# A transformer layer on eight cores: value tiles 13 and 10 in the ring, out tiles 6 and 7 in the yt buffer, norm_ffn's row later

### What does this kernel compute?

```
D_MODEL = 2048; SEQ = 256; N_HEADS_A = N_HEADS_B = 8; HEAD_DIM = 128
hn = rms_norm(h, norm_mix[i])
proj = hn @ w_in[i]          # queries, keys, values of both groups, and the indexer's
out_a = chunked_relpos_attention(qa, ka, va, rel_bias[i])
out_b = dsa_attention(qb, kb, vb, qi, ki, wi)       # top-64 keys by an indexer
h = h + jnp.concatenate([out_a, out_b], axis=-1) @ w_out[i]
h = h + peer_ffn(rms_norm(h, norm_ffn[i]), peer_query[i], peer_sub_keys[i], peer_u[i], peer_v[i])
#   peer_ffn: 8 heads pick 16 experts each; rows of u and v are gathered
gate = jax.nn.sigmoid(rms_norm(h, norm_ple[i]) @ ple_gate[i])
h = h + gate * (p[i] @ ple_proj[i])
```

### What was edited?

Out tiles 6 and 7 leave the ring for the `yt` buffer, once values 0 to 7 have been read. Value tile 12 stays in `stage`. Value tiles 13 and 10 load into the ring. The `later` buffer takes values 14, 11 and 15 and out tiles 8, 9 and 10 (before: values 13, 10, 14, 11, 15 and out 8). The load of norm_ffn's row stands ahead of out tile 12 rather than 9, and its four matmuls stand behind the out projection rather than ahead of it.

```diff
-BESIDE = [("v", t) for t in (12, 13, 10, 14, 11, 15)] + [("out", 8)] + LATE
+IN_YT = [("out", 6), ("out", 7)]
+IN_STAGE = [("v", 12)]
+IN_LATER = [("v", 14), ("v", 11), ("v", 15), ("out", 8), ("out", 9), ("out", 10)]
+BESIDE = IN_YT + IN_STAGE + IN_LATER + LATE
...
-    areas = [cut(stage, 2 * D, D)] + [cut(later, j * D, D) for j in range(6)] + [cut(ytreg, j * D, D) for j in range(2)]
+    areas = [cut(ytreg, j * D, D) for j in range(2)] + [cut(stage, 2 * D, D)] + [cut(later, j * D, D) for j in range(6)]
+    areas += [cut(ytreg, j * D, D) for j in range(2)]
...
-                if (kind, k) == ("out", 9):
+                if (kind, k) == ("out", 12):
                     sp.wait_ge(s_mm, 2)
                     load("gainf", GAINF, d["gainf"])
...
-                if (kind, k) == ("v", 12):
+                if (kind, k) == IN_YT[0]:
+                    sp.wait_ge(tile_used, used(("v", 7)))
+                if (kind, k) == IN_STAGE[0]:
                     sp.wait_ge(score_mm, 1)
-                if (kind, k) == ("v", 13):
+                if (kind, k) == IN_LATER[0]:
                     sp.wait_ge(part_used, PARTS * len(SPLIT))
...
+            pe.wait_ge(mix_ready, 2)
+            for k in range(8, KC):
+                output(k)
+
             pe.wait_ge(loaded["gainf"], 16)
             pe.wait_ge(ones_ready, 1)
             for b in range(B4):
                 ins = mm(blocks(7, b), ONEROW[0:1, :], GAINF[:, BW * b:BW * (b + 1)], start=True, stop=True)
             ins.then_inc(gainf_mm, 1)
-            pe.wait_ge(mix_ready, 2)
-            for k in range(8, KC):
-                output(k)
```

### What did one profiled run look like?

One profiled execution on the slowest core, in us unless ns is written; L12 is line 12 of the kernel. 1 busy time (PEld: TensorE's weight loads), 2 busy tenths in 40 slices (PEclk: granted clock), 3 DMA queues, 4 the chain that ended last, 5 costly groups with the idle time before them and its releaser, 6 DMA issues.

```text
span 562.8 us, 7205 instructions; the slowest of 8 cores (556.4 to 562.8 us)
## 1 busy us (share of the span) xinstructions
PE 338.1 (60%) x2642; PEld 201.3 (36%) x2642; DVE 173.4 (31%) x296; ACT 86.4 (15%) x186; POOL 207.9 (37%) x149
## 2 busy tenths in 40 slices
PE   2799998869999998985556000000000665666594
PEld 2777767649889874841002000000000000000120
DVE  0900511140322742101000787777675000000101
ACT  2623234223323322100011000000001000000001
POOL 0874656506214640000000168989474332310000
PEclk9899999998999998997675555555555655555586
DMA  7999999999979979999999999999999999999994
GB/s 228 349 332 345 340 337 308 329 333 342 342 242 323 342 251 295 342 342 344 342 350 318 336 346 342 346 335 331 323 345 334 345 341 348 317 340 338 338 339 172
DMA packets 27348, 182.82 MB, mean 325 GB/s; under 512 B 3313, under 2 KB 3857, under 8 KB 6321
## 3 DMA queue, kind: packets, MB, share of 16 engines
q1 hardware_dynamic: 17810, 114.97, 60.7%
q0 software_dynamic: 9216, 67.11, 35.1%
q10 hardware_dynamic: 288, 0.27, 0.2%
HBM read 182.09 MB, written 0.26 MB: 324 GB/s over the span
## 4 chain that ended last, share of the span: by engine, by line
DMA 49%; PE 29%; DVE 7%; issue 5%; POOL 5%; ACT 2%; SPq 1%; DVEq 0%; POOLq 0%; ACTq 0%
DMA later<-in_v,expert_index 15%; DMA later<-in_u,expert_index 10%; DMA ring<-in_w_query 9%; DMA ring<-in_w_k 8%; PE bank L1005 5%; DMA later<-in_w_proj 5%; PE bank L948 3%; PE bank L944 3%; PE bank L885 3%; PE bank L945 3%; PE bank L1029 3%; POOL later L370 2%; DMA ring<-in_w_ki 1%; POOL stage L370 1%; DVE later L847 1%
## 5 line engine op out<-in xcount | busy, mean ns | idle before, releaser
L1176 PE MATMUL bank<-later,work 128*32 128x512 f32 x160 | 37.3, 1027 | 148.6 <-DVE work L852 127.2
L393 POOL TENSOR_TENSOR w_lo<-ring,w_hi 128x512 fp32r<-128x512 f32 (+1 forms) x68 | 87.7, 1310 | 80.3 <-ACT w_hi L427 79.1
L885 PE MATMUL bank<-ring,own_t 128*32 128x512 f32 x448 | 64.8, 697 | 19.2 <-DMA ring<-in_w_query 15.3
L944 PE MATMUL bank<-x_hi,w_hi 128*128 128x256 f32 x256 | 66.3, 291 | 8.4 <-ACT w_hi L427 8.4
L1176 PEld LDWEIGHTS bank<-later,work 128*32 128x32 f32 x160 | 4.8, 140 | 179.7 <-issue 179.7
L370 POOL DMA_INDIRECT later<-in_u,expert_index x20 | 40.2, 2012 | 76.1 <-DVE expert_index L836 64.0
L945 PE MATMUL bank<-x_lo,w_hi 128*128 128x256 f32 x256 | 64.8, 285 | 0.0
L944 PEld LDWEIGHTS bank<-x_hi,w_hi 128*128 128x128 f32 x256 | 49.4, 193 | 11.2 <-issue 11.0
L427 ACT ACTIVATE w_hi<-ring 128x512 fp32r<-128x512 f32 (+1 forms) x68 | 38.5, 611 | 90.3 <-DMA ring<-in_w_k 59.8
L847 DVE SCALAR_TENSOR_TENSOR later<-later,work 128x2048 f32<-128x2048 f32 x20 | 45.8, 2292 | 14.4 <-DMA later<-in_u,expert_index 14.2
L945 PEld LDWEIGHTS bank<-x_lo,w_hi 128*128 128x128 f32 x256 | 49.5, 193 | 0.1
(11 more groups left out here) (205 smaller groups left out, 346.0 us busy)
## 6 DMA issues: line engine op xcount, KB each, us to landing
ring<-in_w_k SPq DMA_DIRECT2D x16, 1024.0 KB, 22.8
ring<-in_w_q SPq DMA_DIRECT2D x16, 1024.0 KB, 24.2
ring<-in_w_query SPq DMA_DIRECT2D x16, 1024.0 KB, 26.9
ring<-in_w_out SPq DMA_DIRECT2D x15, 1024.0 KB, 19.0
ring<-in_w_v SPq DMA_DIRECT2D x10, 1024.0 KB, 21.8
ring<-in_w_gate SPq DMA_DIRECT2D x9, 1024.0 KB, 28.7
ring<-in_w_idx SPq DMA_DIRECT2D x16, 520.0 KB, 16.9
later<-in_w_v SPq DMA_DIRECT2D x5, 1024.0 KB, 13.8
```

What stands on the lines that cost most here:

```text
L393: nc.gpsimd.tensor_tensor(WL[:, u, 0:n], w, WH[:, u, 0:n].bitcast(F32), ALU.subtract).then_inc(lo_ready, 1)
L885: ins = mm(blocks(bank, b), lhsT, w[:, BW * b:BW * (b + 1)], start=first, stop=last)
L944: mm(dst, WH[:, u, c], XH[:, k, :], start=k == 0, stop=False)
L1176: ins = mm(blocks(PEERBANK, b), DG[:, g, :], PICKED[pick_slot(n)][:, BW * b:BW * (b + 1)], start=g == 0, stop=g == PICKS - 1)
```

### How fast was the old version?

| | |
|---|---|
| median of 3 runs | 568.35 us (565.87 to 568.85) |
| profiled execution | 564.43 us |
| its span, slowest of 8 cores | 562.8 us (556.4 to 562.8) |
| PE busy | 338.1 us (60%) |
| POOL busy | 207.9 us (37%) |
| DVE busy | 173.4 us (31%) |
| DMA | 182.82 MB, mean 325 GB/s |
| chain that ended last | DMA 49%, PE 29%, DVE 7% |

### What happened to the run time?

Run time went down by 1.0%.

| | before | after |
|---|---|---|
| median | 567.08 us (5 runs) | 562.01 us (5 runs, 561.47 to 562.20) |
| ratio, with its 95% interval | | 0.9896 (0.9876 to 0.9916) |
| profiled execution, span of its slowest core | 564.43 us, 562.8 us | 562.14 us, 560.5 us |
| DMA | 182.82 MB, mean 325 GB/s | 182.82 MB, mean 326 GB/s |

The kernel became faster by 5.1 us by the medians, and by 5.9 us by the ratio (0.0104 x 567.08; its interval is 4.8 to 7.0 us).

What follows compares the result with a forecast made beforehand. The prediction took the kernel to be bound by its DMA engines where the change acts and after it. 568.35 us less 4.5 us for the filled hole gave 563.8 us, with a range of 561.5 to 567.2 us.

Steps and rivals of the forecast that it cites:

- main term: At SyncE's 10.7 us wait for the last key part: filling the hole of idle DMA time gains 4.5 us.
- mechanism: Two more 1.05 MB tiles, issued ahead of the wait for the last key part, keep the DMA engines supplied.
- no later wait takes the gain back: After the hole: queries 2 to 4 replace value tiles, read before the out projection, so queries, routing and gathers move forward.
- two tiles outlast the hole: At the wait for the last key part: two tiles last 6.1 us at 346 GB/s, longer than the hole.
- norm_ffn's row shows neither a cost nor a gain: Behind the out projection: four matmuls, about 1 us, stand beside the sum of squares, in a stretch the backlog covers.
- the size of the hole: In 200 to 215 us: 4.35 us by idle share; 4.7 us by bytes missing in 205 to 215; 4.5 us taken.
- The way to a slower kernel: Queries' start sets the pace: the hole returns as idle DMA ahead of the gathers, late matmuls add 1 us; about 569.5 us.

### Why was the prediction wrong in the size of its main term, though its mechanism held?

**The main cause is the filled hole in the DMA stream, as forecast.** The kernel before let its DMA queue run dry while SyncE waited 10.7 us for the last key part. Over 195 to 225 us the DMA engines were idle for 4.7 us in the mean of the 8 cores, and after the change for 0.7 us, at 335.5 GB/s against 275.2. The change took the time from 567.08 to 562.01 us. The changed kernel with only the issue of value tiles 13 and 10 put back behind that wait took 564.80 us, beside 564.75 us for the kernel before timed with it. With one tile moved ahead of the wait instead of two it took 562.64 us, and with two and norm_ffn's row in its old place 559.52 us.

**That no later wait takes the gain back was right.** The forecast expected the queries, the routing and the gathers all to move forward by the hole. Counted on each core from its first load behind the wait for the last key part to the end of its span, the mean of the 8 cores is 354.8 us before and 349.6 us after. It is 354.8 us with the two tiles held back, 354.3 us with norm_ffn's row moved alone, 351.8 us with one tile moved and 349.3 us with both tiles moved and the row left in place. From the same start, the first gather comes after 113.6 us before and after 109.2 us in the changed kernel. So 4.4 us have passed through the queries and the routing, and 5.1 us (354.76 - 349.64) are there at the end. One detail of the forecast was wrong without weight for the time: it had queries 2 to 4 follow value tiles in place of out tiles, but query 2 takes the slot of value tile 9 in both kernels, and only queries 3 and 4 changed.

**The wait itself did not have to shrink.** It is 10.7 us on all cores before, and after the change 10.7 us on four cores and 11.7 to 12.0 us on the four that ran at a lower clock. The Trainium skill, DMA: Bandwidth & Descriptors (Anatomy of one DMA), says that a semaphore wait happens in the sequencer that issues, while the DMA engines only consume their queues. The traces agree: once two more tiles were queued, the engines were busy for 0.95 of the time or more from 200 to 210 us, around the end of that wait, on five of the changed kernel's cores, and on all eight with the row in its old place. On the other three the share fell as low as 0.81. The forecast that two tiles outlast the hole therefore held nearly: 0.7 us of idle time is left in the mean of the 8 cores, and 0.2 us with the row in its old place.

**norm_ffn's row shows neither a cost nor a gain, as forecast.** The forecast had its load and its four matmuls, moved behind the out projection, change nothing. With both tiles moved and the row left in its old place the kernel took 559.52 us beside 564.75 us for the kernel before (ratio 0.9885), and with the row moved alone 566.20 us (1.0010; the interval, 0.9968 to 1.0053, does not exclude 1 us either way). The four matmuls moved into time in which TensorE waited for ScalarE's squares; that wait fell from 1.77 to 0.68 us.

**The step that failed is the size of the hole.** The forecast took 4.5 us for it, between 4.35 us by the idle share of 200 to 215 us and 4.7 us by the missing bytes of 205 to 215 us. Measured were 5.1 us by the medians and 5.9 us by the ratio, whose interval (4.8 to 7.0 us) leaves the 4.5 out. Left out was the restart, from the same core of the kernel before:

```profile
215.00:220.00 5.00, 3.29 (x28) 0.82 (x20) 2.63 (x9) 2.02 (x6) 0.00 (x0) 0.95 0.98 298
220.00:225.00 5.00, 5.00 (x20) 3.94 (x17) 0.00 (x0) 0.86 (x3) 0.00 (x0) 0.71 1.02 321
225.00:230.00 5.00, 5.00 (x66) 4.28 (x68) 1.75 (x4) 0.84 (x2) 0.00 (x0) 1.00 1.00 349
```

The last two columns are the DMA share and GB/s. Against 346 GB/s the first two stretches lack 48 x 5 + 25 x 5 = 365 KB, or 1.1 us, though the engines count as busy. With them the same core's hole is 4.7 + 1.1 = 5.8 us. Not all of the 1.1 us goes with the hole: with both tiles moved and the row in its old place the same stretches ran at 344 and 328 GB/s, which puts some 0.8 us on the restart and the hole at 5.5 us. By the mean rate of all 8 cores, (335.5 - 275.2) x 30 us = 1.81 MB, or 5.2 us at 346 GB/s. All of these lie within what was measured.

**The forecast of 563.8 us against 562.0.** It was 568.35 less 4.5 us. The kernel before had a median of 568.35 us when the sum was made and 567.08 us over the 5 runs of the comparison. That makes 1.3 us of the 1.8 us between them; the mis-sized term makes the rest.

**The way to a slower kernel did not occur.** It supposed that the start of the queries sets the pace, so that the hole's time comes back as idle DMA ahead of the gathers, about 569.5 us in all. On all 8 cores the DMA share was 0.99 to 1.00 in 270 to 320 us, in both kernels.

### What carries over to other kernels?

In a kernel bound by a DMA stream issued in order, look for a stretch with a low DMA share and ask which wait of the issuing engine it stands behind. The wait need not be shortened: put as many tiles ahead of it as last through it, by sending them to buffers that are free earlier. Size such a hole by missing bytes, from where the rate falls until it is back at its full level and over all cores, and not by idle share alone.

### What was unexpected in the hardware?

After the gap the DMA engines counted as busy while they moved less: on the slowest core of the kernel before 269, 298 and 321 GB/s in the three 5 us stretches behind the hole, against 349 GB/s in the one after them. With the hole closed the same stretches ran at 352, 344 and 328 GB/s (both tiles moved, the row in its old place). Over the 8 cores the mean was 304 and 327 GB/s in 215 to 225 us before, against 342 and 338 with the hole closed. It is not low on every core at once. Core 3 of the kernel before, in 205 to 210 us:

```profile
205.00:210.00 5.00, 4.51 (x42) 1.91 (x38) 2.23 (x7) 0.09 (x1) 1.63 (x1) 1.00 0.99 413
```

It moved 413 GB/s while core 2 moved 128, and 292 GB/s in the next 5 us. Why the rate is low afterwards is not shown. The Trainium skill's HBM Reference (Specifications) gives an effective 358 GB/s per core. With all cores streaming, each of the 8 cores moved 338 to 346 GB/s in 270 to 300 us, in both kernels, which is just below it; the 413 GB/s above lies over it.

The key stage ran at different granted TensorE clocks in different executions of nearly the same instructions. The first 150 us on core 4, after (mean clock 0.88, where 1.00 is 2.4 GHz) and then before (0.97):

```profile
0.00:150.00 150.00, 131.53 (x1004) 108.39 (x1005) 39.63 (x66) 53.50 (x114) 78.17 (x65) 0.88 0.97 323
```

```profile
0.00:150.00 150.00, 124.58 (x1002) 102.48 (x1003) 41.23 (x66) 52.39 (x112) 77.40 (x65) 0.97 0.98 326
```

The last key part was used 2.7 us later in the profiled execution after than in the one before (207.6 against 204.9 us, mean of 8 cores). The tiles' placement is not the cause: with both tiles moved and the row in its old place it was used at 204.5 us. The lower clock is the likely one on cores 4 to 7; on cores 0 and 1, at 0.94 to 0.95 against 0.97 before, the last key part was the latest of all (210.0 and 210.2 us), and that is not explained. The later last key part hides part of the gain where two spans are compared: their means over the cores differ by only 2.5 us (559.7 against 557.2). Counting from an event that both kernels share, as above, shows the 5.1 us.
